# Decode rows ahead of the prompt rows in the first projection, with their q, k, v in four column strips

## The chip, the cores and the metric

One Trainium2 chip, one of its cores. The metric is device time in microseconds (us) of one execution; the profile comes from one profiled execution of the same program. TensorE is called PE, VectorE DVE, ScalarE ACT, GpSimd POOL, SyncE SP. PE and "PEld" (its weight loads) are shown apart.

## What the kernel must compute

One inference step of a two-layer hybrid decoder, for two groups of tokens that share weights: a prompt of 512 tokens and 8 decode tokens, each with 4096 past positions in a paged cache. Cut to the part around the change, which lies in layer 0:

```python
h = rmsnorm(x, norm_mix[l])                       # 512 prompt rows, 8 decode rows, 1024 wide
q, k, v, xr, gr = jnp.split(h @ w_in_a[j], SPLIT_A, axis=-1)   # 5 blocks of 512 columns
# prompt: differential attention over the 512 rows
# decode: for each of the 8 rows
k_past = cache_k[j, page_table].reshape(nb, -1, N_ATT_HEADS, 2, ATT_HD)
o = diff_attn_sample(q, k, v, k_past, v_past, rel_bias, lam)
# then the recurrent branch, the output projection, the expert mixer; then layer 1 and its mixer
```

All matrices are float32. x is 512 and 8 rows of 1024, so a weight block of `w_in_a` is 1024 x 512 (2 MB).

## The kernel before, in words

Rows sit in tiles of 128: tiles 0 to 3 are the prompt, tile 4 (`TILES`) holds the 8 decode rows. Every engine has its own program, written out by hand; semaphores join them. The order of the work around the change is the order of these programs and of three DMA queues (SP's, ACT's, POOL's).

The first stage of layer 0 runs like this.

- **SP** issues, in this order: constants (`ident`, `sel`, `rep`, `small`, `prm`, `places`), four lambda vectors, the recurrent state `h0` and `rgbuf`, `x_prompt` (L510), `x_sample`, the page table (L514), then weight blocks (L525) into a ring of two slots.
- **DVE** waits for all constants, works on lambda, turns the page table into row numbers (which releases POOL to gather key pages, L618), waits for both x, then `norm` makes the squares of all five tiles (L1424), waits for ACT's square root of all five, and writes the five normed tiles (L1439), tile 4 first.
- **PE** transposes the normed tiles (L713, ACT copies them to `hT`, L1106). Then `natural` (L735) multiplies block q: tile 4 first, one prompt tile, then `spread_queries` (L766) multiplies the 8 decode queries by one-hot rows, so that each query stands on all 128 partitions (ACT scales it into `qb`, L1146), then three prompt tiles. Blocks k and v follow with the decode tile last, and between them `head_bias` (L724), two small products for the bias, for which PE waits until ACT has copied a row (L1130). Then `tlayout` twice (L747) for the recurrent branch, and transposes of q and k (L780).
- **DVE**, once `qb` is there, multiplies key pages by the spread query (L1515) and sums them (L1506). 72 of 128 pages (`EARLY`) are done in this way beside PE's projections. Then `snew` (L1528) and a wait for everything that ACT takes from PE up to the bias of the decode rows (`A_QB`, ahead of L1542).
- After that all engines run the loop of `attention_order`: the other key pages, value pages (PE, L816), and prompt attention (`logits`, L828, and so on).

The decode tile has 8 rows: its product loads an 8-column stationary operand and streams the same 512 columns of weights as a prompt tile. In float32 PE runs each product as two instructions (16 instructions for a tile's 8 slices of 128 input channels).

Of the kernel before, what the change touches and what calls it, by code (L numbers as in the profile page):

```python
# [104 lines left out]
def shape_constants():  # L105


    j = np.arange(SEQ + P - 1)
    oh = np.zeros((BUCKETS + 1, SEQ + P - 1), np.float32)
    dist = SEQ - 1 - j  # L110
    ok = dist >= 0
    oh[bucket(dist)[ok], j[ok]] = 1.0
    oh[BUCKETS, ~ok] = 1.0


    b = bucket(PAST - np.arange(PAST))
# [11 lines left out]
    small = np.zeros((P, 16 + 16 + DEC + P + 1), np.float32)  # L128
# [104 lines left out]

def build(nc, ins, outs):
    with ExitStack() as ctx:
        program(nc, ins, outs, ctx)


def program(nc, ins, outs, ctx):
# [14 lines left out]
    small = sb("small", [P, 16 + 16 + DEC + P + 1])  # L254
# [6 lines left out]
    AREA = 36640  # L261
# [15 lines left out]
    lamv = at(24000, 4, HD)  # L277
    selb = area[0:DEC, 34600:34600 + DEC * P].rearrange("p (b c) -> p b c", b=DEC)

    z = at(0, TILES + 1, 3 * AW)  # L280
    qT = at(7680, HEADS, SEQ)
# [65 lines left out]
    pland = at(24300, 2 * TOPK * TOPK)  # L347
# [6 lines left out]
    pqd = at(35616, 2, PH, DP)  # L354
# [47 lines left out]
    consts = sem("consts")  # L402
    x_landed = sem("x_landed")
# [84 lines left out]
    A_Q = 2 * (TILES + 1) + 2 + DEC  # L488
    A_K = 4 * (TILES + 1) + DEC + 4
    A_QB = 2 * (TILES + 1) + 3 * (TILES + 1) + 2 * 2 * RB + 2 * TILES + DEC + 1 + 2 * HEADS  # L490
# [10 lines left out]
    def _(sp):  # L501
        for c, v in (("c_ident", ident[:, :]), ("c_sel", selb[:, :, :]), ("c_rep", rep[:, :]),
                     ("c_small", small[:, :]), ("prm", prm[:, :]), ("c_places", pland)):
            sp.dma_start(v, ins[c]).then_inc(consts, 16)
        for i, n in enumerate(("lambda_q1", "lambda_k1", "lambda_q2", "lambda_k2")):
            sp.dma_start(lamv[:, i, :], ins[n].broadcast_to([P, HD])).then_inc(consts, 16)
        sp.dma_start(h0s[:, :, :], ins["h0"]).then_inc(state_landed, 16)
        sp.dma_start(xd[:, :, :, 0:RGC - 1], ins["rgbuf"]).then_inc(state_landed, 16)
        x3 = ins["x_prompt"].rearrange("(t p) d -> p t d", p=P)
        sp.dma_start(xs[:, 0:TILES, :], x3).then_inc(x_landed, 16)  # L510
        sp.dma_start(xs[0:DEC, TILES, :], ins["x_sample"]).then_inc(x_landed, 16)

# [20 lines left out]
        weight(3)  # L533
# [78 lines left out]
    def _(pool):  # L612
        pool.memset(ones[:, :], 1.0).then_inc(go, 1)
# [62 lines left out]
    def _(pe):  # L676
# [28 lines left out]
        def transposes(norm, order=range(TILES + 1)):  # L705

            for place, t in enumerate(order):
                r = rows(t)
                pe.wait_ge(normed, norm * (TILES + 1) + place + 1)
                for k0 in range(0, KD, 4):  # L710
                    b = abank()
                    for k in range(4):
                        m = pe.transpose(b[:, k * P:k * P + r], hn[0:r, t, (k0 + k) * P:(k0 + k + 1) * P],  # L713
                                         ident[0:r, 0:r])
                    m.then_inc(act_bank_full, 1)
# [11 lines left out]
        def natural(bank_of, ready, lhs, order=range(TILES + 1), after=None):  # L727
# [25 lines left out]
        pe.wait_ge(consts, 16 * 10)  # L753
# [4 lines left out]
        transposes(0, FIRST_ORDER)  # L758
        pe.wait_ge(act_bank_free, 4)

        def spread_queries():

            pe.wait_ge(act_bank_free, na[0] - 1)
            for b_ in range(DEC):
                b = abank()
                pe.matmul(b[:, :], selb[:, b_, :], z[0:DEC, TILES, 0:AW], start=True, stop=True).then_inc(act_bank_full, 1)  # L766

        natural(abank, act_bank_full, hT, FIRST_ORDER, spread_queries)
        for h in (0, 2):
            head_bias(h)  # L770
            natural(abank, act_bank_full, hT, after=lambda: head_bias(h + 1))
        for _ in range(2):
            tlayout(abank, act_bank_full, na)

        pe.wait_ge(act_bank_free, na[0])
# [108 lines left out]
        for _ in range(2):  # L884
            natural(vbank, dve_bank_full, cat)
# [193 lines left out]
        for _ in range(2):  # L1079
            natural(vbank, dve_bank_full, cat)  # L1080
# [4 lines left out]
    def _(act):  # L1085
# [9 lines left out]
        def roots(n):  # L1095
            act.wait_ge(mean_squares_ready, n + 1)
            v = st[:, 40:40 + TILES + 1]
            act.activation(v, v, ACT.Sqrt).then_inc(roots_ready, 1)

        def t_out(norm, order=range(TILES + 1)):  # L1100
            roots(norm)
# [7 lines left out]
        act.dma_start(gain[:, :], ins["gain0"].broadcast_to([P, D])).then_inc(gain_landed, 16)  # L1109
        act.sem_inc(gelu_done, 2)  # L1110
# [30 lines left out]
        for j in range(3):  # L1141
            for place, t in enumerate(FIRST_ORDER if j == 0 else range(TILES + 1)):
                if j == 0 and place == 2:
                    for b_ in range(DEC):
                        b = take()
                        act.mul(qb[:, b_, :], b[:, :], HD ** -0.5).then_inc(act_bank_free, 1)  # L1146
                if j and place == 2:
                    head_bias(2 * j - 1)
                b = take()
                act.copy(z[0:rows(t), t, j * AW:(j + 1) * AW], b[0:rows(t), :]).then_inc(act_bank_free, 1)  # L1150
# [254 lines left out]
        roots(4)  # L1405
# [3 lines left out]
    def _(dve):  # L1409
        step = Chain(dve, dve_steps)  # L1410
        nv, nn = [0], [0]
# [9 lines left out]
        def squares(t):  # L1421

            r = rows(t)
            step(dve.tensor_tensor_reduce(hn[0:r, t, :], xs[0:r, t, :], xs[0:r, t, :], 1.0 / D, EPS,  # L1424
                                          ALU.mult, ALU.add, st[0:r, 40 + t:41 + t]))

        def norm(left, order=range(TILES + 1)):

            n = nn[0]
            nn[0] += 1  # L1430
            for t in left:
                squares(t)
            dve.sem_inc(mean_squares_ready, 1)
            dve.wait_ge(gain_landed, 16 * (n + 1))
            dve.wait_ge(roots_ready, n + 1)
            step(dve.reciprocal(st[:, 40:40 + TILES + 1], st[:, 40:40 + TILES + 1]))
            for place, t in enumerate(order):
                r = rows(t)
                dve.scalar_tensor_tensor(hn[0:r, t, :], xs[0:r, t, :], st[0:r, 40 + t:41 + t], gain[0:r, :], ALU.mult, ALU.mult)\  # L1439
                    .then_inc(normed, 1)  # L1440
                dve.wait_ge(normed, n * (TILES + 1) + place + 1)
            dve.sem_inc(gain_used, 1)
# [14 lines left out]
        dve.wait_ge(consts, 16 * 10)  # L1457
        step(dve.tensor_copy(places[:, :, :, :].rearrange("p a j k -> p (a j k)"), pland))

        for i in range(2):  # L1460
# [5 lines left out]
        dve.sem_inc(key_slots_free, PSLOTS)  # L1466
        dve.sem_inc(value_slots_free, len(vpages) - 1)
        dve.sem_inc(rows_free, GSLOTS)
        dve.sem_inc(coefs_ready, 2)
        dve.sem_inc(indices_turned, 1)  # L1470

        dve.wait_ge(page_table_landed, 16 * PG)
        step(dve.tensor_copy(pgf, pgi))
        step(dve.tensor_scalar(pgf, pgf, float(P // SUB), small[:, 40 + P:41 + P], ALU.mult, ALU.add))
        step(dve.tensor_copy(pgi, pgf))
        dve.sem_inc(page_rows_ready, 1)
        dve.wait_ge(x_landed, 32)
        norm(range(TILES + 1), FIRST_ORDER)

# [19 lines left out]
        dve.wait_ge(act_bank_free, A_Q)  # L1499
# [22 lines left out]
        for n in range(EARLY):  # L1522
            keys_(n)

        dve.wait_ge(scalar_dmas, 16 * 6)
# [556 lines left out]
```

## Time and profile before

| | |
|---|---|
| median of 3 runs | 3516.16 us (3511.66 to 3516.3) |
| span of the profiled execution | 3514.2 us |
| granted TensorE clock, mean | 0.957 |
| PE busy | 3166.5 us (90%) |
| DVE busy | 2641.7 us (75%) |
| first stage, up to the attention loop | about 226.7 us of the span |

The span runs from the first to the last instruction of the profiled execution; the median of the runs is 2.0 us longer. A busy share is a mean over stages with different limits; what a change in the first stage is worth is read from that stage. Times in rows are us from the span's start.

### The profile page before, as it was taken

What the parts mean: (1) busy time and instruction counts of PE and PEld (TensorE: products, weight loads), DVE (VectorE), ACT (ScalarE), POOL (GpSimd) and SP (SyncE); (2) the same over time, 40 slices, a digit from 0 to 9 for tenths busy, and PEclk for the clock granted to TensorE, in tenths of its full rate; (3) what the DMA queues carried; (4) which work ended last, traced back from release to release, by engine and by line L of the source; (5) the groups of instructions that cost most, each with busy time, mean ns of one, the idle gap of its engine ahead of it and who ended that gap; (6) DMA issues with size and microseconds to landing.
All of it is one profiled execution on the core that took longest, in us unless ns stands there. A gap on an engine that the chain in (4) does not pass through costs nothing.

```text
span 3514.2 us, 56871 instructions
## 1 busy us (share of the span) xinstructions
PE 3166.5 (90%) x17422; PEld 2035.5 (58%) x17422; DVE 2641.7 (75%) x5828; ACT 402.2 (11%) x954; POOL 1628.0 (46%) x1447
## 2 busy tenths in 40 slices
PE   6989898999867899999999899899677999999997
PEld 3452224697733566666656685797533666666654
DVE  5997772196999888888777231487999888888777
ACT  1112112111200000000000100111100100000000
POOL 3756650010047655677666000010077666666664
PEclk9999998999989999999999999999888999999999
DMA  5878986033379999999999327324299999999998
GB/s 202 303 267 313 326 283 188 29 109 115 99 267 401 390 410 410 404 410 410 409 410 410 115 79 64 140 69 143 85 380 397 409 410 410 396 410 410 409 410 333
DMA packets 299980, 1021.62 MB, mean 291 GB/s; under 512 B 57805, under 2 KB 59253, under 8 KB 296638
## 3 DMA queue, kind: packets, MB, share of 16 engines
q0 software_dynamic: 188928, 687.95, 51.0%
q1 hardware_dynamic: 84928, 324.07, 24.1%
q10 hardware_dynamic: 25982, 7.72, 2.4%
q8 instruction: 88, 1.44, 0.2%
q14 instruction: 54, 0.44, 0.0%
HBM read 1013.90 MB, written 5.72 MB: 290 GB/s over the span
## 4 chain that ended last, share of the span: by engine, by line
PE 48%; DMA 19%; DVE 15%; issue 13%; POOL 3%; DVEq 1%; ACT 1%; POOLq 0%; SPq 0%; ACTq 0%; PEldq 0%
PE ps L735 7%; DMA hn<-peer_v_in,area 7%; PE ps L1026 7%; PE ps L1017 6%; PE ps L747 6%; PE ps L898 5%; DMA hn<-peer_u_in,area 5%; PE ps L816 4%; PE ps L949 3%; DMA area<-peer_v_in,area 3%; DMA area<-peer_u_in,area 2%; DVE area L1925 2%; PE ps L937 2%; POOL area L641 2%; PE ps L910 2%
## 5 line engine op out<-in xcount | busy, mean ns | idle before, releaser
L641 POOL DMA_INDIRECT area<-peer_u_in,area x396 | 488.7, 1234 | 901.6 <-DVE area L1925 414.9
L1026 PE MATMUL ps<-area 128*128 128x512 f32 x1600 | 741.4, 606 | 35.3 <-DVE area L1913 35.1
L1017 PE MATMUL ps<-hT,area 128*128 128x256 f32 x3200 | 723.3, 379 | 0.0
L1017 PEld LDWEIGHTS ps<-hT,area 128*128 128x128 f32 x3200 | 608.0, 190 | 168.0 <-issue 95.7
L641 POOL DMA_INDIRECT area<-peer_v_in,area x396 | 458.5, 1158 | 363.1 <-DVE xs L1930 150.9
L1026 PEld LDWEIGHTS ps<-area 128*128 128x128 f32 x1600 | 294.1, 192 | 340.2 <-issue 338.3
L1925 DVE CUSTOM_DVE_ANT_0 area<-area,hn 128x1024 f32<-128x1024 f32 x384 | 455.1, 1224 | 27.4 <-DMA area<-peer_u_in,area 21.6
L937 PE MATMUL ps<-area 128*128 128x32 bf16 x6144 | 192.5, 177 | 115.2 <-DVE area L1816 113.0
L937 PEld LDWEIGHTS ps<-area 128*128 128x128 bf16 x6144 | 186.3, 97 | 188.0 <-issue 162.6
L1930 DVE SCALAR_TENSOR_TENSOR hn<-area,hn 128x1024 f32<-128x1024 f32 x192 | 246.0, 1281 | 46.0 <-DMA area<-peer_v_in,area 42.5
L1930 DVE SCALAR_TENSOR_TENSOR xs<-area,xs 128x1024 f32<-128x1024 f32 x192 | 246.3, 1283 | 41.5 <-DMA area<-peer_v_in,area 27.5
L735 PE MATMUL ps<-area,hT 128*128 128x512 f32 (+1 forms) x560 | 253.0, 612 | 7.6 <-DVEq L1988 5.1
L1301 ACT COPY area<-ps 128x256 f32 (+1 forms) x256 | 95.4, 373 | 1353.5 <-PE ps L937 1293.1
L1042 PE MATMUL ps<-area 128*128 128x512 f32 x448 | 243.8, 695 | 3.9 <-DMA area<-peer_v_in 3.7
L618 POOL DMA_INDIRECT area<-cache_k_in,area x128 | 178.1, 1391 | 141.3 <-DVE area L1506 107.1
L747 PE MATMUL ps<-hT,area 128*128 128x260 f32 x1024 | 226.4, 383 | 2.6 <-PE ps L747 1.8
L747 PEld LDWEIGHTS ps<-hT,area 128*128 128x128 f32 x1024 | 193.9, 190 | 35.2 <-issue 5.3
L816 PE MATMUL ps<-area 128*8 128x512 f32 x412 | 197.9, 621 | 3.8 <-DMA area<-cache_v_in,area 3.5
L735 PEld LDWEIGHTS ps<-area,hT 128*128 128x128 f32 (+1 forms) x560 | 97.2, 176 | 160.3 <-issue 151.1
L1515 DVE TENSOR_TENSOR area<-area,hn 128x1024 f32<-128x1024 f32 x128 | 155.8, 1218 | 39.9 <-ACT hn L1146 19.8
L641 POOL DMA_INDIRECT hn<-peer_v_in,area x132 | 145.6, 1103 | 71.3 <-issue 35.9
L1816 DVE TENSOR_TENSOR area<-area 128x256 bf16<-128x256 bf16 x768 | 177.5, 286 | 0.0
(269 smaller groups left out, 3630.9 us busy)
## 6 DMA issues: line engine op xcount, KB each, us to landing
area<-peer_v_in SPq DMA_DIRECT2D x256, 512.0 KB, 6.7
area<-peer_ut_in SPq DMA_DIRECT2D x200, 512.0 KB, 8.7
area<-wq_in SPq DMA_DIRECT2D x8, 2048.0 KB, 18.7
hn<-peer_ut_in SPq DMA_DIRECT2D x28, 512.0 KB, 3.6
gain<-peer_ut_in SPq DMA_DIRECT2D x28, 512.0 KB, 3.6
area<-w_in_c_in SPq DMA_DIRECT2D x6, 2048.0 KB, 7.5
area<-w_in_a_in SPq DMA_DIRECT2D x5, 2048.0 KB, 11.6
area<-peer_u_in,area POOLq DMA_INDIRECT x396
```

Source lines behind the costliest of these rows:

```text
L618: pool.indirect_dma_start(slot.rearrange("p a c -> p (a c)"), None, ins[cache], bass.IndirectOffsetOnAxis(ap=pgi[:, n:n + 1], axis=0)).the ...
L641: pool.indirect_dma_start(ring[r], None, ins[what + str(l)], bass.IndirectOffsetOnAxis(ap=idx[:, i:i + 1], axis=0)).then_inc(rows_landed[r ...
L735: m = pe.matmul(b[0:rows(t), :], lhs[:, k, cols(t)], w[:, k, :], start=(k == 0), stop=(k == KD - 1))
L747: m = pe.matmul(b[:, 0:HALF], w[:, k, c * P:(c + 1) * P], hT[:, k, half * HALF:(half + 1) * HALF], start=(k == 0), stop=(k == KD - 1))
L816: m = pe.matmul(o[0:8, :], s[:, b_, j * SUB + i, :], vpages[g % len(vpages)][:, i, :], start=False, stop=(j == NG - 1 and i == SUB - 1), s ...
L937: m = pe.matmul(ps[6 + c % 2][:, i * CH:(i + 1) * CH], e2[c % 2][:, i // 2, :, i % 2], e1[c % 2][:, part, i // 2, :, i % 2], start=(part = ...
L1017: m = pe.matmul(ps[c % 2][:, 0:DT * P], us[c][:, k, :], hT[:, k, 0:DT * P], start=(k == 0), stop=(k == KD - 1))
L1026: m = pe.matmul(ps[2 + 2 * t + h][:, :], cT[:, c % 2, t * P:(t + 1) * P], vs[c % 2][:, h * 512:(h + 1) * 512], start=False, stop=False, sk ...
L1042: m = pe.matmul(ps[2 + 2 * t + h][:, :], G[0][:, n, t * P:(t + 1) * P], vs[n % 2][:, h * 512:(h + 1) * 512], start=False, stop=False, skip ...
L1816: m = dve.tensor_tensor(e1[c % 2][:, part], hit[c % 2], tokens(2 + part, CH), ALU.mult)
L1925: m = dve.tensor_tensor_reduce(row, row, hn[:, t, :], 1.0, 0.0, ALU.mult, ALU.add, d16[:, q:q + 1])
L1930: dve.scalar_tensor_tensor(acc[i % 2], row, d16[:, q:q + 1], acc[i % 2], ALU.mult, ALU.add).then_inc(rows_free, 1)
```

## The change

The decode rows go first, alone, and the prompt rows follow.

1. DMAs. SP now starts with `x_sample`, `ident`, `sel`, `small`, the page table, weight block q, and only then `x_prompt` and block k. ACT's queue, behind the first gain, takes what SP had first: lambdas, `prm`, `places`, `rep`, `h0`, `rgbuf`.
2. The decode tile is normed and transposed alone; its q is projected and spread over the partitions before any prompt row is normed. ACT takes the root of the decode row, then the two lambda exponentials, then copies the transposed decode rows; the root of the four prompt tiles comes in the middle of the eight copies into `qb`. Normed prompt rows go to `z` instead of `hn` (`qb` lies in `hn`).
3. Of q, k and v the decode rows are made in four column strips: instead of 8 products of 8 x 512, 16 products of 8 x 256, one half of the columns each, whose outputs lie on partitions 0, 32, 64 and 96 of one bank (even and odd slices of the input channels apart). ACT copies the four pieces into `z`'s tile 4, which POOL has cleared, and PE adds them up with a 0/1 matrix (`parts_sum`, two products of 8 x 256); ACT copies the sum.
4. Key products on DVE wait for each decode row's own `qb` instead of all eight.
5. In blocks k and v the decode pieces come first, their sum behind the first prompt tile.

```diff
+        def dec_quarters(b, lhs, w):
...
+            for k in range(KD):
+                for half in range(2):
+                    q, v = quarter(k % 2, half)
+                    m = pe.matmul(b[q:q + DEC, v], lhs[:, k, SEQ:TOK], w[:, k, v], start=(k < 2), stop=(k >= KD - 2),
+                                  skip_group_check=True)
+            return m
...
+        def dec_sum(j):
...
+            pe.wait_ge(act_bank_free, dec_copied[j])
+            b = abank()
+            for half in range(2):
+                v = slice(half * AW // 2, (half + 1) * AW // 2)
+                m = pe.matmul(b[0:DEC, v], parts_sum[:, half, :], z[:, TILES, j * AW:(j + 1) * AW][:, v],
+                              start=True, stop=True)
+            m.then_inc(act_bank_full, 1)
...
-        transposes(0, FIRST_ORDER)
-        pe.wait_ge(act_bank_free, 4)
...
-        natural(abank, act_bank_full, hT, FIRST_ORDER, spread_queries)
+        transposes(0, (TILES,), 0, hn0)
+        pe.wait_ge(act_bank_free, 2)
+        dec_copied = {}
+        w = wblock()
+        dec_rows(0, w)
+        dec_sum(0)
+        pe.wait_ge(act_bank_free, na[0])
+        for b_ in range(DEC):
+            pe.matmul(abank()[:, :], selb[:, b_, :], z[0:DEC, TILES, 0:AW], start=True, stop=True).then_inc(act_bank_full, 1)
+        transposes(0, range(TILES), 1, hn0)
...
+        roots(0, TILES, TILES)
         act.wait_ge(lambda_ready, 1)
         step(act.activation(st[:, 8:10], st[:, 8:10], ACT.Exp))
         act.activation(st[:, 24:28], st[:, 24:28], ACT.Exp).then_inc(lambda_exps_ready, 1)
-        t_out(0, FIRST_ORDER)
+        t_out(0, (TILES,))
...
+        act.wait_ge(dec_rows_cleared, 1)
+        dec_quarters(0)
+        dec_sum(0)
+        for b_ in range(DEC):
+            if b_ == DEC // 2:
+                roots(1, 0, TILES - 1)
+            b = take()
+            act.mul(qb[:, b_, :], b[:, :], HD ** -0.5).then_inc(act_bank_free, 1)
+        t_out(0, range(TILES))
...
+        dve.wait_ge(x_landed, 16)
+        norm(range(TILES), range(TILES), hn0)
...
         for n in range(EARLY):
+            if n % NG == 0:
+                dve.wait_ge(act_bank_free, A_Q + n // NG + 1)
             keys_(n)
```

PE's program at its start, before (`ps` is a bank, `area` holds weights, `z` and the one-hot rows):

```order
L713 MATMUL ps<-ident,hn 128x8 x8
L713 MATMUL ps<-ident,hn 128x128 x32
L735 MATMUL ps<-area,hT 8x512 x8
L735 MATMUL ps<-area,hT 128x512 x8
L766 MATMUL ps<-area 128x512 x8
L735 MATMUL ps<-area,hT 128x512 x24
L724 MATMUL ps<-area 128x320
L724 MATMUL ps<-area 128x319
L735 MATMUL ps<-area,hT 128x512 x16
```

And now, in the same place, up to the middle of block k:

```order
L721 MATMUL ps<-ident,hn 128x8 x8
L740 MATMUL ps<-area,hT 8x256 x16
L750 MATMUL ps<-area,small 8x256 x2
L815 MATMUL ps<-area 128x512 x8
L721 MATMUL ps<-ident,area 128x128 x32
L761 MATMUL ps<-area,hT 128x512 x32
L732 MATMUL ps<-area 128x320
L732 MATMUL ps<-area 128x319
L740 MATMUL ps<-area,hT 8x256 x16
L761 MATMUL ps<-area,hT 128x512 x8
L750 MATMUL ps<-area,small 8x256 x2
```

The spread (L766, now L815) has moved in front of the 32 prompt transposes and of all four prompt tiles of q, and each 8 x 512 group has become sixteen 8 x 256 products and a sum of two.

ACT's program at its start, before (`hT` are the transposed rows, `hn` from L1146 is `qb`):

```order
L1109 DMA gain<-gain_in 128x1024
L1113 ACT_TABLE_LOAD
L1113 ACTIVATE st<-st 128x2
L1114 ACTIVATE st<-st 128x4
L1098 ACT_TABLE_LOAD
L1098 ACTIVATE st<-st 128x5
L1106 COPY hT<-ps 128x4x8 x2
L1106 COPY hT<-ps 128x4x128 x8
```

And now, from the end of its DMA issues on:

```order
L1172 DMA area<-rgbuf_in 128x32x3
L1153 ACT_TABLE_LOAD
L1153 ACTIVATE st<-st 128x1
L1177 ACT_TABLE_LOAD
L1177 ACTIVATE st<-st 128x2
L1178 ACTIVATE st<-st 128x4
L1162 COPY hT<-ps 128x4x8 x2
L1186 COPY area<-ps 8x256 x4
L1194 COPY area<-ps 8x512
L1203 ACTIVATE hn<-ps 128x512 x4
L1153 ACT_TABLE_LOAD
L1153 ACTIVATE st<-st 128x4
```

Ten DMA issues now stand in front of the first root; the lambda exponentials (L1177) still stand ahead of the copies of the decode rows, and a third table load has come among the copies into `qb`.

## Rows read from the trace of the kernel before

**Rows 1.** The page: the span, and busy time of each engine (share, instructions).

```profile
span 3514.2 us, 56871 instructions
PE 3166.5 (90%) x17422; PEld 2035.5 (58%) x17422; DVE 2641.7 (75%) x5828; ACT 402.2 (11%) x954; POOL 1628.0 (46%) x1447
```

**Rows 2.** The chain that ended last, 0 to 400 us: start, us, what.

```profile
29.87 6.18 PE ps L713 x32
36.05 14.03 PE ps L735 x32
50.08 8.61 PE ps L766 x16
58.69 22.61 PE ps L735 x48
...
220.85 0.67 PE ps L780 x4
```

**Rows 3.** The same chain, 80 to 166 us, in full detail.

```profile
82.20 1.31 PE ps L724 x4
...
98.30 1.34 PE ps L724 x4
99.64 22.61 PE ps L735 x48
```

**Rows 4.** Timeline of DVE: start, us, engine, line, what [idle before <-releaser].

```profile
59.41 2.36 DVE L1515 TENSOR_TENSOR area<-area,hn 128x1024 f32<-128x1024 f32 x2 [19.84 <-ACT hn L1146]
...
221.34 0.67 DVE L1528 TENSOR_TENSOR hn<-area 8x512 f32<-8x512 f32 x1
...
225.99 0.16 DVE L1542 TENSOR_TENSOR st<-st 128x1 f32<-128x1 f32 x1 [2.18 <-ACT hn L1179]
```

**Rows 5.** Timeline of all engines, 0 to 45 us; a q behind an engine marks DMA issues.

```profile
0.76 0.42 SPq L504 DMA_DIRECT2D ident<-c_ident_in  x1
...
4.98 0.43 SPq L506 DMA_DIRECT2D area<-lambda_k_in  x1
...
6.64 4.08 SPq L510 DMA_DIRECT2D xs<-x_prompt_in  x1
...
10.16 0.43 DVE L1458 CAST places<-area 128x512 bf16<-128x512 f32 x1 [9.20 <-DMA area<-lambda_k_in]
...
11.41 0.20 ACT L1113 ACTIVATE st<-st 128x2 f32<-128x2 f32 x1 [8.78 <-DVEq L1465]
...
11.86 1.28 ACT L1098 ACT_TABLE_LOAD   x1
...
27.22 6.55 DVE L1439 SCALAR_TENSOR_TENSOR hn<-xs,st,gain 8x1024 f32<-8x1024 f32 x5
...
36.41 0.09 PEld L735 LDWEIGHTS ps<-area,hT 128*8 128x8 f32 x1 [0.34 <-issue]
...
43.05 0.57 ACT L1150 COPY area<-ps 8x512 f32<-8x512 f32 x1 [6.27 <-PE ps L735]
```

**Rows 6.** Stretches: busy time of PE, PEld, DVE, ACT, POOL; clock; DMA share; GB/s.

```profile
2.00:4.00 2.00, 0.00 (x0) 0.00 (x0) 0.00 (x0) 0.62 (x1) 0.00 (x0) 1.00 0.90 308
...
14.00:16.00 2.00, 0.00 (x0) 0.00 (x0) 0.00 (x0) 0.00 (x0) 0.00 (x0) 1.00 1.01 408
```

**Rows 7.** The spread (L766) alone in two stretches: PE, PEld busy; clock; DMA share; GB/s.

```profile
50.00:55.40 5.40, 5.39 (x13) 2.46 (x14) 1.00 0.01 3
55.40:58.60 3.20, 3.20 (x5) 0.71 (x3) 0.51 0.00 0
```

**Rows 8.** ACT's copies of the transposed prompt rows, from the timeline.

```profile
34.44 0.59 ACT L1106 COPY hT<-ps 128x512 f32<-128x512 f32 x1 [0.27 <-PE ps L713]
35.21 1.07 ACT L1106 COPY hT<-ps 128x512 f32<-128x512 f32 x2 [0.19 <-PE ps L713]
```

**Rows 9.** Line L735, 0 to 170 us: duration ns min/median/max, first and last start.

```profile
L735 PE MATMUL ps<-area,hT x240: 592/592/1222, 36.0 to 162.6; 128*128 128x512 f32 x96, 128*8 128x512 f32 x24
```

**Rows 10.** Prompt logits in the attention loop (two products in different row groups), timeline.

```profile
515.93 1.13 PE L828 MATMUL ps<-area 64*128 64x512 f32 x4
```

More of the change, by code:

```diff
@@ L127, in shape_constants @@
     rep = (part[None, :] % DEC == np.arange(DEC)[:, None]).astype(np.float32)
-    small = np.zeros((P, 16 + 16 + DEC + P + 1), np.float32)
+    small = np.zeros((P, 16 + 16 + DEC + P + 1 + 16), np.float32)
+    for half in range(2):
+        for r in range(8):
+            small[:, 41 + P + 8 * half + r] = (part % 32 == r) & (part // 32 % 2 == half)
     small[:, 40 + P] = part % (P // PG)
@@ L703, in wblock, with transposes @@
             return wr[:, n % 2, :, :]
-        def transposes(norm, order=range(TILES + 1)):
-            for place, t in enumerate(order):
+        def transposes(norm, order=range(TILES + 1), placed=0, src=hns):
+            for place, t in enumerate(order, placed):
                 r = rows(t)
@@ L1114, in _, with dec_quarters, dec_sum @@
         act.activation(st[:, 24:28], st[:, 24:28], ACT.Exp).then_inc(lambda_exps_ready, 1)
-        t_out(0, FIRST_ORDER)
+        t_out(0, (TILES,))
+        def dec_quarters(j):
+            b = take()
+            for i in range(2):
+                for half in range(2):
+                    q, v = quarter(i, half)
+                    m = act.copy(z[q:q + DEC, TILES, j * AW:(j + 1) * AW][:, v], b[q:q + DEC, v])
+                    if i + half < 2:
+                        step(m)
+                    else:
+                        m.then_inc(act_bank_free, 1)
+        def dec_sum(j):
+            b = take()
+            act.copy(z[0:DEC, TILES, j * AW:(j + 1) * AW], b[0:DEC, :]).then_inc(act_bank_free, 1)
+        act.wait_ge(dec_rows_cleared, 1)
[4 more added lines that the diff above has]
+                roots(1, 0, TILES - 1)
+            b = take()
+            act.mul(qb[:, b_, :], b[:, :], HD ** -0.5).then_inc(act_bank_free, 1)
+        t_out(0, range(TILES))
         act.wait_ge(normed, TILES + 1)
@@ L1141, in _ @@
         for j in range(3):
[L1142 to L1147, printed above, removed]
+            if j:
+                dec_quarters(j)
+            for t in range(TILES):
+                if j and t == 1:
+                    dec_sum(j)
                     head_bias(2 * j - 1)
                 b = take()
-                act.copy(z[0:rows(t), t, j * AW:(j + 1) * AW], b[0:rows(t), :]).then_inc(act_bank_free, 1)
+                act.copy(z[:, t, j * AW:(j + 1) * AW], b[:, :]).then_inc(act_bank_free, 1)
             if j < 2:
@@ L1419, in take, with squares, norm @@
             return ps[4 + (g - since) % k]
-        def squares(t):
+        def squares(t, dst=hns):
             r = rows(t)
-            step(dve.tensor_tensor_reduce(hn[0:r, t, :], xs[0:r, t, :], xs[0:r, t, :], 1.0 / D, EPS,
+            step(dve.tensor_tensor_reduce(dst[t][0:r, :], xs[0:r, t, :], xs[0:r, t, :], 1.0 / D, EPS,
                                           ALU.mult, ALU.add, st[0:r, 40 + t:41 + t]))
-        def norm(left, order=range(TILES + 1)):
-            n = nn[0]
-            nn[0] += 1
+        def norm(left, order=range(TILES + 1), dst=hns):
             for t in left:
-                squares(t)
+                squares(t, dst)
             dve.sem_inc(mean_squares_ready, 1)
[L1434 to L1437, printed above, removed]
-                r = rows(t)
[L1439 to L1442, printed above, removed]
+            dve.wait_ge(gain_landed, 16 * (nn[0] // (TILES + 1) + 1))
+            roots_taken[0] += 1
+            dve.wait_ge(roots_ready, roots_taken[0])
+            v = st[:, 40 + min(order):41 + max(order)]
+            step(dve.reciprocal(v, v))
+            for t in order:
+                r = rows(t)
+                dve.scalar_tensor_tensor(dst[t][0:r, :], xs[0:r, t, :], st[0:r, 40 + t:41 + t], gain[0:r, :],
+                                         ALU.mult, ALU.mult).then_inc(normed, 1)
+                nn[0] += 1
+                dve.wait_ge(normed, nn[0])
+            if nn[0] % (TILES + 1) == 0:
+                dve.sem_inc(gain_used, 1)
         def add_out():
@@ L1456, in _ @@
         step(dve.memset(st[:, :], 1.0))
[L1457 to L1458 removed]
+        dve.sem_inc(key_slots_free, PSLOTS)
+        dve.sem_inc(value_slots_free, len(vpages) - 1)
+        dve.sem_inc(rows_free, GSLOTS)
+        dve.sem_inc(coefs_ready, 2)
+        dve.sem_inc(indices_turned, 1)
+        dve.wait_ge(dec_x_landed, 16)
+        norm((TILES,), (TILES,), hn0)
+        dve.wait_ge(first_consts, 16 * 3)
+        dve.wait_ge(page_table_landed, 16 * PG)
+        step(dve.tensor_copy(pgf, pgi))
+        step(dve.tensor_scalar(pgf, pgf, float(P // SUB), small[:, 40 + P:41 + P], ALU.mult, ALU.add))
+        step(dve.tensor_copy(pgi, pgf))
+        dve.sem_inc(page_rows_ready, 1)
+        dve.wait_ge(consts, 16 * 7)
         for i in range(2):
@@ L1465, in _ @@
         dve.sem_inc(lambda_ready, 1)
[L1466 to L1478, printed above, removed]
+        step(dve.tensor_copy(places[:, :, :, :].rearrange("p a j k -> p (a j k)"), pland))
         step(dve.memset(xp[:, :, 0:RGC - 1], 0.0))
```

111 lines of the change are left out of this document (71 added, 40 removed).

## The prediction

> **What bounds the kernel now.** I read the page first: PE is busy for 90% of the span, DVE for 75% [rows 1]; a mean that says little of the first 227 us, where the change lies. So next the chain of waits over that stretch. Before 29.87 us it goes through DMAs and DVE (inputs, page table, norms); from there to 220.85 us it is PE without a break: transposes, block q with the spread in it, blocks k and v, the recurrent branch's two blocks [rows 2]. Then the timeline of DVE, as the second candidate. DVE idles 19.84 us for the first spread query, begins the key pages at 59.41, works without a gap to 221.34, finishes the decode rows' own scores, and then waits only 2.18 us for ACT, which follows PE [rows 4]. So both engines end the stage almost together, PE last: whoever shortens PE alone gains 2.2 us at most, and whoever shortens both gains the smaller of PE's gain and DVE's gain + 2.2. The attention loop after it starts from the same state (72 key pages done), so I let its start, and the end of the kernel, move by that amount.
>
> The sum is made against the profiled span, 3514.2 us; the median of the runs, 3516.2, is 2.0 above it. I take the difference over to the median.
>
> **When the decode strips can start on PE.** Three things must be there.
> The weight block is the seventh issue on SP; twelve issues took from 0.76 to 6.64, 0.49 each [rows 5], so it is issued at about 3.7. Ahead of it and beside it are some 1.1 MB (gain 0.5, places 0.26, lambdas, constants), with its own 2.1 MB 3.2 MB; from 2 us on at the 308 to 408 GB/s of these stretches [rows 6] it lands between 10 and 12.4.
> The decode row's norm is short: one square, one root behind ten DMA issues of ACT (5.7) and a table load of 1.28, one normed tile of 1.31 (6.55 / 5) [rows 5]: about 9.
> The third is in ACT's order: the copies of the transposed decode rows stand behind the lambda exponentials, and these wait for DVE, which waits for the constants. The last of those is the eighth issue on ACT (4.7). Before, the last constant was issued at 4.98 and seen at 10.16, 5.2 later, and the exponential came 1.25 after that, 0.43 of it a cast that now stands behind [rows 5]. So 4.7 + 5.2 + 0.8 and some 1.2 for exponentials and copies: 12.
> Both ends near 12 are without collisions; if the constants' small packets wait behind the weight block, x and the next block (7.5 MB at 308 GB/s), it is 26. I take 14, near the end whose rows are like it.
>
> **Cost of the strips.** A tile of 8 x 512 is 16 instructions; 32 took 14.03, so 0.438 each and 7.0 a tile [rows 2]. The new group has 32 instructions of 256 columns, 0.219 each. Nothing in the trace shows column strips. Bounds: one after another 7.0, four at once 1.75. The nearest row is the pair of logits products that stand in different rows of the array: four instructions of 512 columns in 1.13 [rows 10], where one after another would be 1.75 and one product alone 0.88 + 0.15 (duration 0.592 less spacing 0.438 [rows 9]). They run side by side with some 0.1 lost. I take 2.2 for the group, near the lower end.
> The Trainium skill, "TensorE: Matmul & The Clock Gate", Part 3 (The mechanism), speaks against it: a weight load runs under a matmul in flight only if the two use different row groups, and the four strips all use every row. Here the trace does not bear it out: loads of 8 columns, 0.09 each, went on all through the 8-row tile [rows 5] at a spacing of 0.438, less than the duration alone [rows 9]. What it would give is the second rival below.
>
> **Block q, step by step.** PE begins cold. Its first transposes went at 0.59 + 0.27 = 0.86 for four and quickened to 0.54 a bank only at 35.2, over 5 us after their start [rows 2, 8]; so I reckon at half clock up to the prompt transposes. Strips 4.4: 14 to 18.4. ACT's four copies one behind the other, each below the 0.57 of an 8x512 copy [rows 5], 2.2: 20.6. The sum, four instructions at half clock, 1.75: 22.4. ACT's copy 0.57 and two hand-overs: 23.3. The spread: at full clock 13 instructions took 5.4, and then the clock fell to 0.51 and three more took 3.2 [rows 7]; an operand of 8 rows does not hold the clock up, so cold it is 16 x 0.85 = 13.7 against 8.61 before [rows 2]: 37.0. That is a price of 5 us which the change pays for starting early. The prompt transposes, 6.2 as before: 43.2; 0.3 to hand over; four prompt tiles 28.0: 71.5. Before, the last tile of q ended at 58.69 + 22.61 = 81.3 [rows 2]. **Gain 9.8.**
>
> **Blocks k and v.** Each loses an 8-row tile (7.0) and gets strips 2.2, a sum 0.9 and 0.4 of wait: `head_bias` in the middle waits for ACT's row copy, ahead of which one more copy now stands. PE's wait there grows, and behind it only prompt tiles are queued. Gain 3.5 each, **7.0**. The half-clock stretch that follows the second bias product (48 instructions in 22.61 instead of 21.0 [rows 3]) I leave as it is.
>
> **What hides the rest.** PE's gain is 16.8. DVE's: ACT's fourth copy at 23.3 + 4 x 1.71 + 0.8 = 30.9, table load and root 1.5, reciprocal 0.2, four normed tiles 5.2: keys start at 38 instead of 59.4, 21.4 earlier, with the 2.2 of wait 23.6. So DVE has 6.8 to spare and PE still ends the stage. x must land by 27 for its four squares (1.3 each) to be done before the root; w, x and the next block are 24 at the slow rate. The table load among the `qb` copies, POOL's clearing and the page gathers (about 10 us earlier) lie beside PE's spread. If keys started after 44.8, DVE would be late next.
>
> Sum: 9.8 + 7.0 = 16.8; 3516.2 - 16.8 = **3499**. Its own range, from start 12 to 18 and strips 1.75 to 3: 3496 to 3504.
>
> **Rivals.**
> *The strips run one after another* (7.0). For it: no row shows columns side by side. Against: the logits pair. Fourteen us of full rows would lift the clock after 5.2: strips 9.6 instead of 4.4, but then the sum saves 0.9 and the spread is 8.0 instead of 13.7; q gains 11.2, k and v lose 1.3 each. Gain 8.6: 3508.
> *Loads stand between the strips*: 1.75 + 32 x 0.09 = 4.6 a group at full clock, 6.4 in q. q gains 7.8, k and v 1.1 each. Gain 10: 3506. Against it stand the loads under the 8-row tile [rows 5, 9]. This is the case that the page's rule describes.
> *The constants come late* and ACT holds the decode copies: each us of start past 14 costs one. At 26 the gain is 4.8: 3511. For it: the lambda packets are many and share the engines with 16 KB rows.
> *The clock is up before the spread*: spread 8.0, sum 0.9. Gain 23.4, just under DVE's: 3493.
> *Slower*: each strip product pays load (0.09) and its full way through the array (0.154) besides 0.219, since the next one goes to another strip: 14.8 a group. With the clock lifted the gain is 29.6 - 3 x group, so -15: 3531. It turns against the change above 9.9 a group, and by more than 0.2% above 12.2. Against: the logits pair, the loads under the tile.
>
> **Chances.** Forecast 0.58; clock up 0.10; one after another 0.10; loads between 0.08; late constants 0.08; slower 0.06. About 0.2% (7 us) can be told from no change. Faster by more: 0.58 + 0.10, most of the 3506 and 3508 cases (0.06 each) and a little of the late start (0.02): 0.82. Within: 0.12. Slower: 0.06. The range, 3491 to 3513, takes in all but the slower case and the tails.
>
> **What would show it.** In the changed profile: the strips of k in about 2.2 us (7.0: one after another); PE's first strip at 12 to 18, and what ACT waits for ahead of the decode copies; the spread at 1.7 a product; DVE's first key product near 38; q's last prompt tile ending near 71; DVE waiting some 9 us, no longer 2, ahead of the loop; the loop starting near 210. Wrong if the strips cost above 4, if the lambda wait holds ACT past 18, if DVE comes last, or if the loop gives the time back.

## The result and the profile after

| | before | changed |
|---|---|---|
| median of 4 runs each, us | 3513.91 (3508.64 to 3516.3) | **3490.0** (3486.19 to 3495.36) |
| ratio, 95% interval | | 0.9934 [0.992, 0.9948] |
| the same two kernels timed again | 3509.84 (15 runs) | 3492.09 (5 runs), 0.9946 [0.9931, 0.9962] |
| profiled execution, span | 3514.2 | 3484.4 |

The change gains 23.9 us by the first measurement and 19 by the second (0.0054 x 3509.84; its interval reaches from 13 to 24). The forecast was 17, and 3490.0 lies 1.0 us below the lower end of its range. The sign and the way were forecast, the size was not. As the second interval takes in 17, the size is better read from the profiles than from the times.

Span and engines come first, from the page of the changed kernel, to be read against [rows 1]:

```profile
span 3484.4 us, 57022 instructions
PE 3151.8 (90%) x17482; PEld 2035.2 (58%) x17482; DVE 2642.6 (76%) x5829; ACT 407.1 (12%) x968; POOL 1622.6 (47%) x1448
```

The shares have not moved; as before, they say nothing of the first 200 us. The chain of waits does (changed kernel, 0 to 420 us: start, us, what):

```profile
4.37 11.46 DMA rep<-c_rep_in
17.29 3.65 PE ps L740 x32
...
22.61 1.04 PE ps L750 x4
...
24.31 13.77 PE ps L815 x16
38.08 5.41 PE ps L721 x32
43.48 27.48 PE ps L761 x64
...
71.87 1.31 PE ps L732 x4
73.18 1.84 PE ps L740 x32
...
82.08 0.97 PE ps L750 x4
...
85.25 20.81 PE ps L761 x48
...
106.91 1.34 PE ps L732 x4
...
141.45 28.31 PE ps L796 x128
...
204.65 1.23 DVE area L1607
```

Before, PE's share of the chain began with the prompt transposes at 29.87, and block k began with its bias products at 82.20 [rows 2, 3]. Now PE begins at 17.29 with strips (L740), their sum (L750) and the spread (L815), and the bias products of block k (L732) stand at 71.87: 10.3 earlier. At the start of the recurrent branch, whose first products stood at 163.50 before and stand at 141.45 now, it is 22.05: blocks k and v have given another 11.7. The first key product of the loop comes at 204.65 instead of 226.67: 22.0. Behind that the shift grows to 29.8 at the end of these two executions. Between the second profile of each kernel it is 19.7 at the loop and 21.0 at the end, between the third 20.9 and 16.3, so that growth belongs to the executions and not to the change.

What PE waited for at the start is in the timeline of the changed kernel (start, us, engine, line, what [idle before <-releaser]):

```profile
15.85 0.22 DVE L1564 CUSTOM_DVE_ANT_0 area<-area 128x64 f32<-128x64 f32 x1 [4.72 <-DMA rep<-c_rep_in]
...
16.63 0.20 ACT L1177 ACTIVATE st<-st 128x2 f32<-128x2 f32 x1 [7.18 <-DVEq L1568]
...
17.29 3.60 PE L740 MATMUL ps<-area,hT 128*8 128x256 f32 x32 [6.48 <-ACT hT L1162]
...
39.18 2.36 DVE L1607 TENSOR_TENSOR area<-area,hn 128x1024 f32<-128x1024 f32 x2 [0.21 <-DVE area L1527]
```

A small constant, `rep`, issued at 4.37, is seen by DVE only at 15.85; the lambda exponentials wait for DVE, ACT's copies stand behind them, and PE waits 6.48 us for these. DVE begins its key products at 39.18 (59.41 in [rows 4]). And this is DVE ahead of the loop:

```profile
200.90 0.67 DVE L1623 TENSOR_TENSOR hn<-area 8x512 f32<-8x512 f32 x1
...
203.96 0.16 DVE L1637 TENSOR_TENSOR st<-st 128x1 f32<-128x1 f32 x1 [0.60 <-ACT hn L1267]
```

It waits 0.60 there, where it waited 2.18 [rows 4]: PE gained a little more than DVE, and in this execution they finish almost together. The second and the third profile of the changed kernel have, in the same place:

```profile
205.72 0.16 DVE L1637 TENSOR_TENSOR st<-st 128x1 f32<-128x1 f32 x1 [1.98 <-ACT hn L1267]
...
204.91 0.16 DVE L1637 TENSOR_TENSOR st<-st 128x1 f32<-128x1 f32 x1 [1.71 <-ACT hn L1267]
```

The kernel before waits 1.84 and 2.96 in its other two. So PE still ends the stage in all three profiles of the changed kernel, by 0.6 to 2.0 us.

The strips themselves, line L740 between 70 and 80 us (duration ns min/median/max, first and last start, shapes):

```profile
L740 PEld LDWEIGHTS ps<-area,hT x32: 85/90/90, 73.1 to 74.4; 128*8 128x8 f32 x32
L740 PE MATMUL ps<-area,hT x32: 379/379/383, 73.1 to 74.6; 128*8 128x256 f32 x32
```

32 instructions of 0.379 with 32 loads of 0.09 between them are done in 1.84. One after another they would need at least 32 x 0.219 = 7.0.

### The profile page after: what moved, and what is told of

Its sections match the earlier page's. It is cut to its first block, busy times and chain, and to the rows that moved or that the text cites. A ratio compares the mean times of both kernels' runs of the same rounds, so it can differ in the third digit from the quotient of the medians.

```text
span 3484.4 us, 57022 instructions
## 1 busy us (share of the span) xinstructions
PE 3151.8 (90%) x17482; PEld 2035.2 (58%) x17482; DVE 2642.6 (76%) x5829; ACT 407.1 (12%) x968; POOL 1622.6 (47%) x1448
## 3 DMA queue, kind: packets, MB, share of 16 engines
q10 hardware_dynamic: 31118, 8.21, 2.6%
## 4 chain that ended last, share of the span: by engine, by line
PE 51%; DMA 17%; DVE 14%; issue 12%; POOL 3%; ACT 1%; DVEq 1%; POOLq 0%; ACTq 0%; PEldq 0%
PE ps L1081 9%; PE ps L1072 8%; DMA hn<-peer_v_in,area 7%; PE ps L796 6%; PE ps L953 5%; PE ps L784 4%; PE ps L1004 4%; PE ps L871 4%; DMA hn<-peer_u_in,area 3%; DMA area<-peer_v_in,area 3%; PE ps L761 2%; DMA area<-peer_u_in,area 2%; PE ps L992 2%; PE ps L965 2%; DVE area L2020 2%
## 5 line engine op out<-in xcount | busy, mean ns | idle before, releaser
L1072 PEld LDWEIGHTS ps<-hT,area 128*128 128x128 f32 x3200 | 608.0, 190 | 168.0 <-issue 95.7
L796 PE MATMUL ps<-hT,area 128*128 128x260 f32 x1024 | 226.4, 383 | 2.5 <-PE ps L796 1.9
L796 PEld LDWEIGHTS ps<-hT,area 128*128 128x128 f32 x1024 | 193.9, 190 | 35.1 <-issue 5.3
L649 POOL DMA_INDIRECT hn<-peer_v_in,area x132 | 153.3, 1162 | 71.5 <-issue 32.0
L953 PE MATMUL ps<-hT,area 128*128 128x128 f32 x1536 | 178.3, 280 | 0.0
L953 PEld LDWEIGHTS ps<-hT,area 128*128 128x128 f32 x1536 | 177.6, 197 | 0.1
L1906 DVE TENSOR_TENSOR area<-area 128x1024 bf16<-128x1024 bf16 x256 | 175.3, 685 | 0.0
## 6 DMA issues: line engine op xcount, KB each, us to landing
area<-w_in_a_in SPq DMA_DIRECT2D x5, 2048.0 KB, 11.6
```

The costliest lines, as they stand in the source:

```text
L649: pool.indirect_dma_start(ring[r], None, ins[what + str(l)], bass.IndirectOffsetOnAxis(ap=idx[:, i:i + 1], axis=0)).then_inc(rows_landed[r ...
L796: m = pe.matmul(b[:, 0:HALF], w[:, k, c * P:(c + 1) * P], hT[:, k, half * HALF:(half + 1) * HALF], start=(k == 0), stop=(k == KD - 1))
L953: m = pe.matmul(b[:, c * P:c * P + P], wqs[g][:, k, c * P:(c + 1) * P], hT[:, k, cols(t)], start=(k == 0), stop=(k == KD - 1))
L1072: m = pe.matmul(ps[c % 2][:, 0:DT * P], us[c][:, k, :], hT[:, k, 0:DT * P], start=(k == 0), stop=(k == KD - 1))
```

## The experiments

The loop's start means its first key product. For the kernel before it is 226.67, 226.06 and 226.51 in three profiled executions (mean 226.4), for the changed kernel 204.65, 206.40 and 205.59 (mean 205.5).

**Order without strips.** The decode rows go first and the DMAs stand in the new order, but each group is one tile of 8 x 512, with no sum.

```diff
             for k in range(KD):
-                for half in range(2):
-                    q, v = quarter(k % 2, half)
-                    m = pe.matmul(b[q:q + DEC, v], lhs[:, k, SEQ:TOK], w[:, k, v], start=(k < 2), ...)
+                m = pe.matmul(b[0:DEC, :], lhs[:, k, SEQ:TOK], w[:, k, :], start=(k == 0), stop=(k == KD - 1))
...
-        dec_sum(0)
```

> The changed kernel's order and DMAs, but decode rows of q, k, v as one product group of 8 x 512 (no strips, no sum). My theory: the strips are worth 7.0 - 1.84 - 0.97 - 0.4 = 3.8 us in each of blocks k and v, 7.6 in both, and nothing in q, because sixteen full-row instructions lift PE's clock so that the spread runs in 8.6 instead of 13.8. The first key product of the attention loop (204.65 in the changed kernel) comes at about 210, the median near 3495 us. Rival: the strips are worth as much in q too; then the spread stays at 13.8, the loop starts near 217 and the median is near 3502.

Measured: 3497.97 (before 3510.61), ratio 0.9968 [0.9956, 0.998]; loop at 214.80. Its chain, DVE's wait ahead of the loop, and two stretches of its spread (PE, PEld, DVE, ACT, POOL busy; clock; DMA share; GB/s):

```profile
17.30 9.83 PE ps L738 x16
...
27.84 12.16 PE ps L810 x16
...
114.25 6.96 PE ps L738 x16
...
214.80 1.23 DVE area L1593
```

```profile
214.12 0.16 DVE L1623 TENSOR_TENSOR st<-st 128x1 f32<-128x1 f32 x1 [8.21 <-ACT hn L1253]
```

```profile
27.80:29.80 2.00, 1.96 (x5) 0.99 (x6) 1.97 (x4) 0.60 (x1) 0.00 (x0) 0.99 1.01 386
29.80:40.00 10.20, 10.20 (x14) 3.49 (x13) 4.50 (x7) 4.96 (x8) 0.00 (x0) 0.50 0.71 202
```

The order alone gains 11.6 (226.4 - 214.8), and DVE waits 8.21 for PE: here PE alone ends the stage. The strips, added to it, gain 10.15 between these two profiles (214.80 - 204.65): 8.3 in k and v and 1.83 in q. My theory had a full tile holding the clock up for the whole spread, so that strips would be worth nothing in q; the clock did rise, to 0.99, but fell to 0.50 two us into the spread, which took 12.16 and not 8.6. That part of the theory fell.

**Strip by strip.** The same 16 products, all of one strip before the next.

```diff
-            for k in range(KD):
-                for half in range(2):
+            for half, part in ((0, 0), (0, 1), (1, 0), (1, 1)):
+                for k in range(part, KD, 2):
                     q, v = quarter(k % 2, half)
```

> The same sixteen products per block as the changed kernel, but in the order of the strips: four products of one strip, then four of the next, instead of one of each in turn. Theory (products overlap only with neighbours that stand in other strips): a group at full clock goes from 1.84 to between 5.5 and 7.0 us, blocks k and v 4 to 5 us longer each, loop start near 210, median near 3497. Rival (it is the strips' small size that is cheap, or PE takes products out of turn): the group stays at 1.84 and nothing moves.

Measured: 3494.57, ratio 0.9951 [0.9933, 0.9969]; its chain:

```profile
17.30 5.86 PE ps L740 x31
...
75.41 4.44 PE ps L740 x32
...
212.03 1.23 DVE area L1607
```

4.44 instead of 1.84 at the full clock, the loop 6.5 later than the changed kernel's mean. A full tile takes 6.96, so of the 5.1 that alternating strips save, 2.6 come from the alternation; the other 2.5 come with this order too. It was quicker than I expected of it (5.5 to 7.0). The trace says this much of it: in five stretches of some 0.85 us from 75.30 on, 5, 8, 8, 8 and 3 loads are begun, and in the first of them only four product instructions run, one after another. That looks as if the end of one strip ran beside the start of the next; the trace names no strip, so this is not shown.

**Decode copies ahead of the lambda exponentials.** This takes the wait for `rep` out of PE's way.

```diff
+        t_out(0, (TILES,))
         act.wait_ge(lambda_ready, 1)
         step(act.activation(st[:, 8:10], st[:, 8:10], ACT.Exp))
         act.activation(st[:, 24:28], st[:, 24:28], ACT.Exp).then_inc(lambda_exps_ready, 1)
-        t_out(0, (TILES,))
```

> The changed kernel with ACT's two lambda exponentials behind its copies of the transposed decode rows instead of ahead of them. Theory: PE's first strip waited for the constants by way of these exponentials; it now starts when the weight block has landed, at about 14.5 instead of 17.29, and the loop starts about 2 us earlier (DVE's root cannot move more than 1.8, since the squares of the prompt rows end at 29.9). Median near 3488. Rival: the weight block itself lands at 17; then nothing moves.

Measured: 3489.67, ratio 0.9937 [0.9921, 0.9954]; its chain:

```profile
3.63 11.99 DMA area<-w_in_a_in
...
15.77 3.64 PE ps L740 x32
...
83.65 22.51 PE ps L761 x48
```

The strips start 1.5 earlier and then meet the next late thing, the weight block at 15.6. The loop starts at 204.71, where the gain is eaten by a stretch of half clock in block k: 48 instructions in 22.51, where the changed kernel's first profile has 20.81. What such a stretch is tied to is a question for the repeats below. The times can't tell this kernel from the changed one.

**Spread with an operand of all 128 rows.** The 0/1 matrix that adds up the strips spreads the row as well, so the spread reads the four pieces directly, and the sum moves behind it.

```diff
-            pe.matmul(abank()[:, :], selb[:, b_, :], z[0:DEC, TILES, 0:AW], start=True, stop=True)...
+            for half in range(2):
+                m = pe.matmul(b[:, v], parts_sum[:, half, b_:b_ + 1].broadcast_to([P, P]), z[:, TILES, 0:AW][:, v], ...)
```

> The changed kernel with the spread made straight from the four pieces, by an operand of 128 rows (a column of the 0/1 sum matrix, repeated), two products of 256 columns for each decode row; the sum of q comes behind it. Theory: the 8-row operand let the clock fall, which cost 5.2 us; with 128 rows the clock stays up, the spread's 32 instructions take about 7 us of PE, but ACT's root in the middle now waits for the prompt's squares (29.9), so the first key product comes near 37 instead of 39.2, and since DVE ends the stage only 0.6 us ahead of PE, the loop starts 2 to 2.7 us earlier and not 5. Rival: an operand of equal columns does not hold the clock up either, the spread stays near 13.8, and only the sum's 1.7 us is gained on PE.

Measured: 3488.01, ratio 0.9935 [0.992, 0.9951]; its chain:

```profile
22.67 5.66 PE ps L817 x16
28.96 1.28 ACT L1158
...
36.24 2.36 DVE area L1612 x2
...
202.09 1.23 DVE area L1612
```

The 32 products of the spread were issued between 22.7 and 31.4, ACT's root included, instead of 13.77, and the recurrent branch starts at 135.11, 7.3 before the changed kernel's mean (142.36). But the loop comes only 3.5 earlier than the mean: from 36.24 on this chain is DVE's key products, no longer PE (with one wait of 0.86, at 112.96, for a key page). PE's half clock in the spread was a price, as forecast; DVE takes half of what is saved there.

**Strips alone.** The kernel before, its order and its DMAs, with strips and sums in q, k and v.

```diff
+            dec_quarters(abank(), hT, w).then_inc(act_bank_full, 1)
...
             for t in range(TILES):
                 if t == 1:
+                    dec_sum(j)
                     after()
```

> The kernel before, in its own order and with its own DMA order, but with the decode rows of q, k and v in four strips and summed. Theory: two engines end the first stage. PE gains about 3 us in block q and 8 in k and v, but DVE's keys start only those 3 us earlier (near 56 instead of 59.4), so DVE ends the stage and the loop's first key product comes near 221.5 (226.67 before): a gain of 5 us, median 0.15% under before. Rival: PE alone ends the stage; then the whole 11 us are gained and the loop starts near 215.

Measured: 3505.25 (11 runs; before 3509.84, 15 runs), ratio 0.999 [0.9981, 0.9999]; its chain, then DVE's timeline:

```profile
34.59 1.84 PE ps L743 x32
...
55.36 2.36 DVE area L1588 x2
```

```profile
219.69 0.16 DVE L1615 TENSOR_TENSOR st<-st 128x1 f32<-128x1 f32 x1
```

PE reaches the recurrent branch at 148.57, 14.7 before the mean of the kernel before (163.23), and the loop starts only 6.0 earlier, at 220.37. DVE no longer waits: the row that showed 2.18 of idle time has none. Its keys start at 55.36, 4.1 earlier than in [rows 4], and with the wait that is gone this is all the gain there is. Order alone 11.6, strips alone 6.0, both 20.9: more than the sum, because strips shorten PE, the order starts DVE's keys, and the loop waits for both: with the order alone DVE waits 8.21 for PE, with strips alone it does not wait at all.

**Repeats.** The kernel before and the changed kernel, unchanged, profiled again, once beside the runs above and once later.

> The kernel before once more, for a second profile. In the first one PE ran at half clock for 3.4 us behind the second bias product of block k and of block v, 1.8 us lost each time; in the changed kernel and in two of its variants none came, in a third one came. Theory: such a stretch belongs to the execution and not to the program, so that this profile may show none, one or two; the loop starts between 223 and 227. Rival: it belongs to the order before, and both come back in the same places.

> The changed kernel once more. Same theory: 0 to 2 half-clock stretches in blocks k and v, the loop's first key product between 204.6 and 206.5 (DVE is 0.6 us behind, so at most about 2 come through), median between 3486 and 3492. Rival (the new order has none by itself): none again.

> The kernel before, third profile. Theory: half-clock stretches in blocks k and v fall as they will (two in the first profile, one in the second), block k and v without one take 39.2 us, and the loop starts between 223 and 227. Rival: there are always one or two.

> The changed kernel, third profile. Theory: block k and v without a half-clock stretch take 35.0 us, one with a stretch 36.7; 0 to 2 stretches (none in the first profile, one in the second); the loop's first key product between 204.6 and 206.5. Rival: never more than one, since the order has made them rarer.

Single times of the kernel before were 3508.72 and 3504.61; the changed kernel had 3492.09 in the 5 runs of the table and 3488.25 in the last one. Loop starts were 226.06 and 226.51, 206.40 and 205.59. The chains of blocks k and v show what moved between executions of one program: first the kernel before, then the changed kernel.

```profile
84.59 15.64 PE ps L735 x32
...
102.42 20.91 PE ps L735 x48
...
125.52 13.95 PE ps L735 x32
```

```profile
85.34 20.81 PE ps L761 x48
...
120.42 22.51 PE ps L761 x48
```

32 instructions take 13.95 or 15.64, 48 take 20.9 or 22.5: one stretch of half clock costs 1.7. The kernel before has 2, 1 and 2 of them in its three profiles (six blocks), the changed kernel 0, 1 and 0. They are not tied to one place: [rows 3] have one behind the second bias product, this second execution of the kernel before has its one behind the first. So their number and place change between executions of one program, as the theory had it. But the rivals, always one or two before and never more than one after, came true as well: whether the program makes them more or less frequent is not settled by this.

**Best version, two tries.** Full-row spread and early copies together, with the page gathers of POOL held until x has landed; in the first try the root of the prompt rows also moves behind all eight copies into `qb`.

```diff
+        pool.wait_ge(x_landed, 16)
...
-            if b_ == DEC // 2:
-                roots(1, 0, TILES - 1)
...
+        dec_sum(0)
+        roots(1, 0, TILES - 1)
```

> The changed kernel with the lambda exponentials behind the decode copies, the spread straight from the pieces by 128-row operands, the prompt's root behind all eight copies into qb, and POOL's first page gather behind the landing of the prompt rows. Theory: strips start near 15.8, x lands near 19.4 instead of 24.8, but DVE's chain for the decay constants runs until 22.9 and holds the squares, so that keys start near 35.3 and the loop near 201, 1 us before the variant with the spread alone (202.1) and 3.8 before the changed kernel (204.65); PE is 3 us ahead of DVE. Median near 3486. Rival: the first key pages land too late behind the prompt rows, keys start near 38 and nothing is gained on the changed kernel.

Measured: 3488.04, ratio 0.9936 [0.9921, 0.995]; its timeline:

```profile
22.10 1.08 POOL L626 DMA_INDIRECT area<-cache_k_in,area  x1 [19.83 <-DMA xs<-x_prompt_in]
...
33.05 0.18 DVE L1529 RECIPROCAL st<-st 128x4 f32<-128x4 f32 x1 [4.83 <-ACT st L1159]
...
38.73 2.36 DVE L1612 TENSOR_TENSOR area<-area,hn 128x1024 f32<-128x1024 f32 x2 [0.21 <-DVE area L1532]
```

The keys start at 38.73 and the loop at 203.63, worse than the full-row spread alone: DVE waits 4.83 for a root that now comes last on ACT. Neither theory had named that wait; the rival's 38 came, but not for its reason, since no key page was waited for at 38.73. The second try leaves the root in the middle of the copies.

```diff
             if b_ == DEC // 2:
+                roots(1, 0, TILES - 1)
```

> The changed kernel with three edits: lambda exponentials behind the decode copies, the spread straight from the pieces by 128-row operands, POOL's first page gather behind the landing of the prompt rows; the prompt's root stays in the middle of the copies into qb. Theory: DVE ends the stage, and its start is set by the root; with the squares done at 28.2 and the table loaded before that, the four normed tiles end near 34, keys start near 34 (39.2 in the changed kernel, 36.2 with the spread alone, 38.7 with the root behind all copies), and the loop's first key product comes near 200. Median near 3486. Rival: the first pages, gathered later, are not there at 34; then the first product waits for a DMA and nothing is gained over 36.2.

Measured: **3484.38** (5 runs; before 3511.13, 9 runs), ratio 0.9928 [0.9914, 0.9941]; its timeline:

```profile
15.60 3.60 PE L741 MATMUL ps<-area,hT 128*8 128x256 f32 x32 [4.77 <-DMA area<-w_in_a_in]
...
28.43 0.18 DVE L1530 RECIPROCAL st<-st 128x4 f32<-128x4 f32 x1 [0.44 <-ACT st L1159]
...
34.10 2.36 DVE L1613 TENSOR_TENSOR area<-area,hn 128x1024 f32<-128x1024 f32 x2 [0.21 <-ACT hT L1168]
...
199.31 1.22 DVE L1613 TENSOR_TENSOR area<-area,hn 128x1024 f32<-128x1024 f32 x1
```

The reciprocal waits 0.44 instead of 4.83, the keys start at 34.10 and the loop at 199.31, both as forecast, the loop 6.2 before the changed kernel's mean. It has the lowest median and the earliest loop of the kernels run; its interval overlaps that of the changed kernel, so the step from one to the other rests on the loop's start, here of one profile.

## Why the prediction missed

**The bound.** Right: the loop starts when both PE and DVE are through, and what helps only one is worth little. Strips alone and the full-row spread each shortened PE by more than the loop gained, and their chains end in DVE.

**Block q.** Forecast 9.8, measured 10.3 (means of three profiles each: the bias products of k begin at 82.52, then at 72.23), from terms that partly cancel. The start was 17.29 instead of 14: the late constants, a rival given 0.08, came in a small form. Between strips and spread, strips in q took 3.65 (4.4 forecast), ACT's four copies 1.55 (2.2) and the sum 1.04 (1.75). The spread took 13.77 against 13.7, and the prompt transposes 5.41 (6.2). q ended at 70.96 (71.5).

The clock did not go as forecast, half all through. It was up for the sum and for the first 0.3 us of the spread, and then fell (changed kernel; PE, PEld, DVE, ACT, POOL busy; clock; DMA share; GB/s):

```profile
22.60:23.70 1.10, 1.03 (x4) 0.28 (x4) 0.31 (x2) 0.02 (x1) 0.00 (x0) 1.00 1.02 421
24.30:24.60 0.30, 0.29 (x1) 0.29 (x2) 0.00 (x0) 0.00 (x0) 0.00 (x0) 1.00 1.07 451
24.60:38.00 13.40, 13.40 (x16) 4.66 (x14) 9.28 (x13) 5.56 (x9) 0.00 (x0) 0.50 0.92 308
```

So the condition of the rival "the clock is up before the spread", given 0.10, came true, and its price, a spread of 8.0, did not: under an operand of 8 rows the clock fell again. It did so 5.4 us into the spread in the kernel before [rows 7], 1.9 us with the order alone and 0.3 us here; the sum's term was too high because the clock was up, and that the spread came out at 13.77 and not below owes something to luck.

**The strips.** 1.84 at the full clock; 2.2 was forecast from the logits pair. All four strips run side by side at nearly no loss. The rivals "one after another", "loads between" and "slower" are all excluded by that one row. The Trainium skill, "TensorE: Matmul & The Clock Gate", Part 3 (The mechanism), lists loads as overlapping with matmuls in flight only where the row group differs; the trace disagrees with that line, with 32 loads of 0.09 (2.9 us in all) inside 1.84, all of them on the same rows. The same section also lets a load into the background weight buffer go ahead, which would fit this row; the trace does not show which buffer a load goes to. The same page of the Trainium skill (Measured speedup vs the span model) takes a pack of tiles as one matmul plus some 4 ns for each further tile; an estimate by it, with the spacing of 0.219 put for the matmul (its row has a duration of 0.379), is 8 x 0.231 = 1.85 for eight rounds of four, and there the trace agrees.

**Blocks k and v: the step that failed.** I sized them at 3.5 each, 7.0. Measured over three profiles each, from the bias products of k to the recurrent branch, they went from 80.71 to 70.13: 10.6 (11.7 in the first pair of profiles). Two things were mis-sized. A block without any stretch of half clock gains 4.17 (39.2 in the kernel without strips, 35.04 with them), because the group costs 1.84 and the hand-overs hardly anything more: 8.3 for both blocks, 1.3 over the forecast. The other 2.3 is the sentence that left "the half-clock stretch that follows the second bias product" as it is. [Rows 3] showed it in one execution, and I took it as fixed, there before and after. It comes and goes: five in six blocks of the kernel before, one in six of the changed kernel, and three in 14 over the seven profiles of kernels that have both alternated strips and the new order (three profiles of the changed kernel, and one each of the lambda, the full-row and the two best-version kernels). The kernels with the order alone, with strips alone and with the products strip by strip have none in two blocks each. So outside the kernel before it came in three of 20 blocks. Whether the change makes it rarer, and which half of it, or these few executions do, stays open. I gave that stretch no range, so the forecast's own range, 3496 to 3504, was far too narrow; the wide one reached down by the clock in the spread, which was not where the gain came from.

**The base.** 3516.2 was the median of three runs. Three later series of the kernel before have medians of 3510.61, 3509.84 and 3511.13 (11, 15 and 9 runs), so the base stood some 5 us too high. Of the 9.4 us between the sum's 3499.4 (3516.2 - 16.8) and 3490.0 this is the larger part, and the gain that was sized 4 too low is the rest. From a base of 3511 the same sum would have given 3494, some 4 off and inside the wide range: that the time fell outside it took both.

**DVE's room.** Forecast: keys at 38, 6.8 us to spare, PE last, some 9 us of waiting. Keys came at 39.18, PE gained 5.2 more than forecast in the first pair of profiles, and of the room 0.60 was left there (1.98 and 1.71 in the other two). The 9 was also a slip: DVE's 2.18 plus 21.4 less 16.8 is 6.8, and I had added the 2.2 twice. Had PE gained 0.6 to 2.0 more, DVE would have been the bound, as it was in the kernels with strips alone and with the full-row spread.

**From loop start to the end.** Forecast that the end moves as the loop's start does: 20.9 on the mean of three profiles, and the mean span fell from 3507.9 to 3485.6, 22.4. That step held, as far as spans can tell that differ by up to 11.5 between profiles of one kernel.

## What to carry to other kernels

Products of a few rows can be split by output columns into four strips, alternated product by product, and then cost about a quarter (1.84 for 6.96, and 0.97 for the sum); ordered strip by strip half of that saving is lost. Where two engines end a stage within 2 us of each other, price a change for both of them: alone, the two halves of this one were worth 11.6 and 6.0, together 20.9. A stretch of half clock seen in one profile may be gone in the next execution: profile twice before leaving it in a sum, and give it a range. A base of three runs was some 5 us off here, a third of the forecast gain: time the kernel before more often than that.

## What the runs showed of the hardware

- Four neighbouring strip products start side by side: 32 instructions of 0.379 in 1.84 us, against 4.44 for the same instructions strip by strip.
- An operand of 8 rows does not hold TensorE's clock at its upper level of 2.4 GHz: even behind 9.83 us of full-row products the clock fell to 0.50, 1.9 us into the spread, and in the changed kernel it fell 0.3 us into it; with an operand of 128 rows its instructions stood 0.427 apart until 26.6 and 0.216 from there on, so the clock rose during the spread and stayed up. (The products went from 512 to 256 columns with the same edit, so the rows were not changed alone.)
- A small constant on ACT's queue needed 11.46 us from issue to sight beside weight blocks and x, where the last constant before needed 5.2 [rows 5].
